# Expert sums kept token by token on top of the residual, with the gate rows spread before the router

**Trace summary.** One profiled execution on the slowest core, in us unless ns is written; L12 is line 12 of the kernel. 1 busy time (PEld: TensorE's weight loads), 2 busy tenths in 40 slices (PEclk: granted clock), 3 DMA queues, 4 the chain that ended last, 5 costly groups with the idle time before them and its releaser, 6 DMA issues.

```text
span 1830.3 us, 31874 instructions
## 1 busy us (share of the span) xinstructions
PE 1717.9 (94%) x14271; PEld 1063.5 (58%) x14271; DVE 632.0 (35%) x1021; ACT 518.7 (28%) x823; POOL 92.7 (5%) x106
## 2 busy tenths in 40 slices
PE   4999998999999899988999999999999899988997
PEld 2899986999898789987333423333333333423333
DVE  2487675444445568685300101111101011110112
ACT  2445543333333355542100111112111111111111
POOL 3020041000000010040000000000000000000000
PEclk8999998999999999997999999999999999999998
DMA  9364686677773544437477899999999999999990
GB/s 348 119 237 145 209 297 211 230 258 279 258 263 132 185 169 150 154 138 280 155 305 295 312 402 399 399 399 386 390 391 392 400 400 401 397 399 398 398 381 25
DMA packets 208340, 525.68 MB, mean 287 GB/s; under 512 B 5172, under 2 KB 11522, under 8 KB 201040
## 3 DMA queue, kind: packets, MB, share of 16 engines
q1 hardware_dynamic: 205952, 519.68, 76.1%
q0 software_dynamic: 2256, 4.01, 0.9%
HBM read 521.93 MB, written 1.74 MB: 286 GB/s over the span
## 4 chain that ended last, share of the span: by engine, by line
PE 77%; DMA 10%; DVE 6%; issue 2%; ACT 2%; POOL 1%; SPq 1%; POOLq 0%; DVEq 0%; ACTq 0%
PE ps L1961 12%; PE ps L2007 10%; PE ps L1539 10%; PE ps L1540 9%; PE ps L1541 9%; DMA raw<-in_w_e_gate_dram 6%; PE ps L1967 5%; PE ps L1948 5%; PE ps L1955 4%; PE ps L1545 3%; PE ps L2023 2%; DVE wlo L947 2%; PE ps L1603 2%; PE ps L1920 1%; DMA e_raw<-in_w_e_gate_dram 1%
## 5 line engine op out<-in xcount | busy, mean ns | idle before, releaser
L1539 PE MATMUL ps<-acts_hi,whi 128*128 128x256 f32 x1600 | 463.7, 290 | 18.4 <-DVE wlo L947 5.6
L1540 PE MATMUL ps<-acts_lo,whi 128*128 128x256 f32 x1600 | 455.0, 284 | 0.0
L1541 PE MATMUL ps<-acts_hi,wlo 128*128 128x256 f32 x1600 | 454.8, 284 | 0.0
L1539 PEld LDWEIGHTS ps<-acts_hi,whi 128*128 128x128 f32 x1600 | 309.0, 193 | 38.1 <-issue 24.8
L947 DVE TENSOR_TENSOR wlo<-raw,whi 128x1024 fp32r<-128x1024 f32 (+1 forms) x220 | 265.0, 1247 | 190.1 <-ACT whi L623 189.8
L1540 PEld LDWEIGHTS ps<-acts_lo,whi 128*128 128x128 f32 x1600 | 309.3, 193 | 0.8 <-issue 0.7
L1541 PEld LDWEIGHTS ps<-acts_hi,wlo 128*128 128x128 f32 x1600 | 309.2, 193 | 0.0
L623 ACT ACTIVATE whi<-raw 128x1024 fp32r<-128x1024 f32 (+1 forms) x220 | 219.7, 1050 | 83.1 <-DMA raw<-in_w_ff_gate_dram 32.9
L1955 PE MATMUL ps<-raw,KTt 128*32 128x512 f32 x384 | 167.5, 592 | 1.7 <-DMA raw<-in_w_e_gate_dram 1.7
L1499 DVE TENSOR_TENSOR big<-ps,big 96x512 f32<-96x512 f32 x28 | 19.2, 687 | 392.7 <-ACT big L872 392.7
L1961 PE MATMUL ps<-e_raw,KTt 128*32 128x512 f32 x1056 | 154.0, 592 | 0.0
(11 more groups left out here) (307 smaller groups left out, 2032.7 us busy)
## 6 DMA issues: line engine op xcount, KB each, us to landing
e_raw<-in_w_e_down_dram SPq DMA_DIRECT2D x40, 2048.0 KB, 19.0
raw<-in_w_e_up_dram SPq DMA_DIRECT2D x32, 2048.0 KB, 19.1
e_raw<-in_w_e_gate_dram SPq DMA_DIRECT2D x32, 2048.0 KB, 17.3
raw<-in_w_ada_dram SPq DMA_DIRECT2D x24, 2048.0 KB, 8.2
raw<-in_w_e_gate_dram SPq DMA_DIRECT2D x24, 2048.0 KB, 17.1
e_raw<-in_w_e_up_dram SPq DMA_DIRECT2D x24, 2048.0 KB, 19.1
raw<-in_w_in_dram SPq DMA_DIRECT2D x22, 2048.0 KB, 8.9
raw<-in_w_e_down_dram SPq DMA_DIRECT2D x16, 2048.0 KB, 19.0
```

Source lines behind the costliest of these rows:

```text
L1539: mm(out, a_hi, b_hi, start=start, stop=False, skip_group_check=shared)
L1540: mm(out, a_hi, b_lo, start=False, stop=False, skip_group_check=shared)
L1541: return mm(out, a_lo, b_hi, start=False, stop=stop, skip_group_check=shared)
```

**Timings so far.**

| what | us |
|---|---|
| measured, median of 3 runs | 1833.43 (1827.62 to 1835.29) |
| the profiled execution's own time | 1832.15 |
| its span | 1830.3 |
| TensorE busy | 1717.9 (94%) |
| VectorE busy | 632.0 (35%) |
| ScalarE busy | 518.7 (28%) |

**Task.**

```python
def moe_swiglu(h, w_router, w_g, w_u, w_d):
    t = h.reshape(-1, D_MODEL)
    top_v, top_i = lax.top_k((t @ w_router).astype(jnp.float32), TOP_K)      # top 2 of 8
    top_w = jax.nn.softmax(top_v, axis=-1)
    gate = jnp.sum(jax.nn.one_hot(top_i, N_EXPERTS) * top_w[..., None], axis=1)
    out = jnp.zeros_like(t)
    for e in range(N_EXPERTS):
        out = out + gate[:, e:e + 1] * swiglu(t, w_g[e], w_u[e], w_d[e])     # D_FF_E = 3584
    return out.reshape(shp)

    h2 = rmsnorm(x, P['g_norm2'][l]) * (1 + scale2) + shift2
    x = x + gate2 * moe_swiglu(h2, ...)        # gate2: one row of 1024 per token group
```

**Patch.** The residual x and the gate rows are brought to token rows before the router: TensorE turns xT (16 turns) and spreads gate2 over 128 partitions (16 products of a broadcast column with the identity), and ScalarE copies the eight banks to `acc` and `gate2`. The clearing of fT goes. A scatter now takes selT as the weights and gives tokens on partitions, in four products of 512 columns; the first two wait for the first half of y_tok alone (`y_first`). VectorE multiplies each bank by the gate rows in PSUM and adds it to `acc`. Behind the last item, each quarter of `acc` is stored when its sum is done; the closing modulation pass, turns and copies go. Some scratch tiles move, and two waits on earlier stores come in.

```diff
+RES_BANKS = (4, 5, 7, 6, 1, 3, 5, 7)
+def res_part(n):
+    return ((0, 0), (0, 1), (1, 0), (1, 1))[n % 4]
...
-        fT = big[:, 6144:8192].rearrange("p (k t) -> p k t", k=KT)
+        acc = big[:, 6144:8192].rearrange("p (g d) -> p g d", g=2)
...
+        gate2 = [x[:, :, :].rearrange("p s n -> p (s n)")[:, 0:D] for x in (KV, tokN)]
... (sync)
-            sp.wait_ge(fin_kept, 4)
-            sp.dma_start(y_prompt[0], xtok[:, 0, :]).then_inc(y_stored, 16)
-            sp.dma_start(y_sample[0], xtok[:, 1, :]).then_inc(y_stored, 16)
+            for r in range(4):
+                half = slice(512 * (r // 2), 512 * (r // 2) + 512)
+                sp.wait_ge(out_ready, r + 1)
+                sp.dma_start((y_prompt, y_sample)[r % 2][0, :, half], acc[:, r % 2, half]).then_inc(y_stored, 16)
... (gpsimd)
             pool.wait_ge(piece_used, 2 * (MIX[-1][-1] + 1))
-            pool.memset(fT, 0.0).then_inc(sum_cleared, 1)
             pool.dma_start(wr, w_router[0].rearrange("(k p) e -> p k e", p=P)).then_inc(router_in, 16)
... (scalar)
             norm_root(3)
+            act.wait_ge(stored, 64 * DEPTH)
+            for n, b in enumerate(RES_BANKS):
+                t, half = res_part(n)
+                dst = gate2[t] if n >= 4 else acc[:, t, :]
+                act.wait_ge(res_turned, n + 1)
+                act.activation(dst[:, 512 * half:512 * half + 512], ps[:, b, :], ACT.Copy).then_inc(res_kept, 1)
             act.wait_ge(hF_done, 16)
...
                 act.wait_ge(down_done, i * CHUNKS + CHUNKS)
+                act.activation(y_tok[0:rows, 0:512], ps[0:rows, B_Y, :], ACT.Copy).then_inc(y_first, 1)
                 if S == 4:
-                    act.activation(y_tok, flat2(ps[:, B_Y:B_Y + 2, :]), ACT.Copy).then_inc(y_kept, 1)
+                    act.activation(y_tok[0:rows, 512:1024], ps[0:rows, B_Y + 1, :], ACT.Copy).then_inc(y_kept, 1)
...
-            for b in range(4):
-                act.wait_ge(fin_t, b + 1)
-                act.activation(xtok[:, b // 2, 512 * (b % 2):512 * (b % 2) + 512], ps[:, b, :], ACT.Copy)\
-                    .then_inc(fin_kept, 1)
... (vector)
-            def add_scattered(i):
+            def add_scattered(i, done):
                 for r in range(4):
+                    half = slice(512 * (r // 2), 512 * (r // 2) + 512)
+                    part = acc[:, r % 2, half]
+                    gated = ps[:, SCATTER_BANKS[r], :]
                     dve.wait_ge(sc_fill, i * 4 + (r + 1))
-                    f = fT[:, 2 * r:2 * r + 2, :].rearrange("p a b -> p (a b)")
-                    tt(f, ps[:, SCATTER_BANKS[r], :], f, ALU.add).then_inc(item_added, 1)
+                    tt(gated, gated, gate2[r % 2][:, half], ALU.mult).then_inc(sc_gated, 1)
+                    dve.wait_ge(sc_gated, i * 4 + (r + 1))
+                    tt(part, gated, part, ALU.add).then_inc(done, 1)
...
-            add_scattered(last)
-            dve.wait_ge(item_added, last * 4 + 4)
-            for j in range(KT):
-                for g in range(2):
-                    r = xT[:, j, TOK * g:TOK * g + TOK]
-                    ins = stt(r, fT[:, j, TOK * g:TOK * g + TOK], modT[:, 1, 40 + j, g:g + 1], r, ALU.mult, ALU.add)
-            ins.then_inc(moe_done, 1)
+            add_scattered(last, out_ready)
... (tensor)
             stat(3)
+            for n, b in enumerate(RES_BANKS):
+                t, half = res_part(n)
+                if n >= 6:
+                    pe.wait_ge(res_kept, RES_BANKS.index(b) + 1)
+                for k in range(4 * half, 4 * half + 4):
+                    out = ps[:, b, P * (k % 4):P * (k % 4) + P]
+                    if n < 4:
+                        ins = turn(out, xT[:, k, tok(t)])
+                    else:
+                        ins = mm(out, modT[:, 1, 40 + k, t:t + 1].to_broadcast([P, P]), ident, start=True, stop=True)
+                ins.then_inc(res_turned, 1)
             pe.wait_ge(router_in, 32)
...
+                if p % 2 == 0:
+                    pe.wait_ge(res_kept, 4 if p == 0 else 8)
                 for g in range(2):
                     for k in (2 * p, 2 * p + 1):
                         ins = turn(ps[:, 4 + 2 * g + k // 4, P * (k % 4):P * (k % 4) + P], hF[:, k, tok(g)])
...
             def scatter(i, S):
                 rows = STRIP * S
-                pe.wait_ge(y_kept, i + 1)
+                pe.wait_ge(y_first, i + 1)
                 pe.wait_ge(selT_kept, i + 1)
                 for r in range(4):
-                    for jj in range(2):
-                        j = 2 * r + jj
-                        ins = mm(ps[:, SCATTER_BANKS[r], NT * jj:NT * jj + NT], y_tok[0:rows, P * j:P * j + P],
-                                 selT[0:rows, :], start=True, stop=True)
-                    ins.then_inc(sc_fill, 1)
+                    if r == 2:
+                        pe.wait_ge(y_kept, i + 1)
+                    mm(ps[:, SCATTER_BANKS[r], :], selT[0:rows, TOK * (r % 2):TOK * (r % 2) + TOK],
+                       y_tok[0:rows, 512 * (r // 2):512 * (r // 2) + 512], start=True, stop=True).then_inc(sc_fill, 1)
...
-            pe.wait_ge(moe_done, 1)
-            for b in range(4):
-                for k in range(4 * (b % 2), 4 * (b % 2) + 4):
-                    ins = turn(ps[:, b, P * (k % 4):P * (k % 4) + P], xT[:, k, tok(b // 2)])
-                ins.then_inc(fin_t, 1)
```

More of the change, by code:

```diff
@@ L350, in build @@
         ohk = qk[:, 1400:1400 + ITEMS * VIRT].rearrange("p (k e) -> p k e", k=ITEMS)
-        wide = KV[:, :, :].rearrange("p s n -> p (s n)")[:, 0:2 * ITEMS * VIRT].rearrange("p (t k e) -> p t k e", t=2, k=ITEMS)
+        wide = tokA[:, :, :].rearrange("p s n -> p (s n)")[:, 0:2 * ITEMS * VIRT]\
+            .rearrange("p (t k e) -> p t k e", t=2, k=ITEMS)
+        gate2 = [x[:, :, :].rearrange("p s n -> p (s n)")[:, 0:D] for x in (KV, tokN)]
         vals = qk[:, 740:740 + 6 * NEXP].rearrange("p (q t e) -> p q t e", q=3, t=2)
@@ L380, in build @@
          mask_done, pos_done, tab_done, staged, sel_done, selT_t, selT_kept, xe_t, xe_kept,
-         gate_done, up_done, part_done, up_parted, up_sum, e_hid, e_turn, e_kept, down_done, y_parted, y_kept, sc_fill, moe_done, fin_t,
-         fin_kept, pair_exp, item_added, sum_cleared, y_stored) = map(sem, (
+         gate_done, up_done, part_done, up_parted, up_sum, e_hid, e_turn, e_kept, down_done, y_parted, y_first, y_kept, sc_fill,
+         res_turned, res_kept, sc_gated, pair_exp, item_added, out_ready, y_stored) = map(sem, (
              "ff_act_done ff_hid_done ff_hi ff_lo ff_read lg_done h2_turned h2_kept "
              "mask_done pos_done tab_done staged sel_done selT_t selT_kept xe_t xe_kept "
-             "gate_done up_done part_done up_parted up_sum e_hid e_turn e_kept down_done y_parted y_kept sc_fill moe_done fin_t "
-             "fin_kept pair_exp item_added sum_cleared y_stored").split())
+             "gate_done up_done part_done up_parted up_sum e_hid e_turn e_kept down_done y_parted y_first y_kept sc_fill "
+             "res_turned res_kept sc_gated pair_exp item_added out_ready y_stored").split())
         def cols(w, l, a, n):
@@ L509, in _ @@
                 item_loads(e, i)
-            sp.wait_ge(fin_kept, 4)
-            sp.dma_start(y_prompt[0], xtok[:, 0, :]).then_inc(y_stored, 16)
-            sp.dma_start(y_sample[0], xtok[:, 1, :]).then_inc(y_stored, 16)
-            sp.wait_ge(y_stored, 32)
+            for r in range(4):
+                half = slice(512 * (r // 2), 512 * (r // 2) + 512)
+                sp.wait_ge(out_ready, r + 1)
+                sp.dma_start((y_prompt, y_sample)[r % 2][0, :, half], acc[:, r % 2, half]).then_inc(y_stored, 16)
+            sp.wait_ge(y_stored, 64)
             sp.wait_ge(stored, 64 * DEPTH)
@@ L905, in experts @@
                 act.wait_ge(down_done, i * CHUNKS + CHUNKS)
+                act.activation(y_tok[0:rows, 0:512], ps[0:rows, B_Y, :], ACT.Copy).then_inc(y_first, 1)
                 if S == 4:
-                    act.activation(y_tok, flat2(ps[:, B_Y:B_Y + 2, :]), ACT.Copy).then_inc(y_kept, 1)
+                    act.activation(y_tok[0:rows, 512:1024], ps[0:rows, B_Y + 1, :], ACT.Copy).then_inc(y_kept, 1)
                 else:
-                    ins = act.activation(y_tok[0:rows, 0:512], ps[0:rows, B_Y, :], ACT.Copy)
                     if S == 3:
@@ L1431, in column @@
                 return a.unsqueeze(2).to_broadcast([P, a.shape[1], NEXP])
+            dve.wait_ge(stored, 64 * DEPTH)
             link(stt(key, counts, 8.0, rconst(K_KEY, 8), ALU.mult, ALU.add))
@@ L1506, in experts @@
                     if ch == 0 and (not isinstance(i, int) or i):
-                        add_scattered(i - 1 if isinstance(i, int) else u + (OTHERS - 1))
+                        add_scattered(i - 1 if isinstance(i, int) else u + (OTHERS - 1), item_added)
                     if ch == E_SELECT and more is not None:
@@ L1514, in experts @@
                         .then_inc(y_kept, 1)
-            dve.wait_ge(sum_cleared, 1)
```

(1 more changed line is left out.)

**Predicted.** The prediction took the expert stage to alternate between the weight stream and TensorE, so gains come from the two ends: 10 us (tail) + 4 (head) = 14 off 1833.4, or 1819 us, range 1812 to 1827.

**Outcome.** Faster: a run takes 0.83% less time than it did.

The changed kernel took 1816.0 us, the median of four runs (1815.04 to 1819.76), against 1832.19 for the kernel before (1827.62 to 1835.29): a ratio of 0.9917, with a 95% interval of 0.9891 to 0.9944. The profiled execution took 1816.51 us, with a span of 1814.7 (before 1830.3).

What follows compares the result with a forecast made beforehand.

Steps and rivals of the forecast that it cites:

- the tail: From the last y to the end: modulation pass, turns of x and last copies go, 10 us less.
- the head: Routing ahead of the experts: new work fills TensorE's 5.75 us gap at the upper clock, logits 4 us sooner.
- The pace of the tail: Last scatter: VectorE sets the pace, 8 x 0.72 = 5.8 us, last store at about 1815.7 instead of 1825.9.
- The stores: End of the span: it ended 4.4 us after the stores were issued; no gain was forecast there.
- The carry to the end: Expert stage: a shift of the routing ahead should carry through to the end.
- The way to slower: Seven items: four more gating operations, 2.8 us, delay first down products; 19 us on against 14 off, 1839 us; slower 0.04.
- the earlier start alone: Rival for the last scatter waiting for all of y: only the start moves, tail grows 0.9 us at most; no chance given.

**Why the prediction was right, and which terms were off.**

The main cause of the measured gain is that the closing chain is gone from behind the last sum: the modulation pass (4.29 us), the turns of x on TensorE with the copies on ScalarE (4.3), and the storing of whole outputs only after them. With that chain and the whole stores put back behind the new sums, the chain's result unused, the kernel took 1826.79 us instead of 1816.0: 10.8 of the some 15 to 16 us went back. With the chain left out of the kernel before, and the output stored in quarters, 9.7 us came off by the ratio (0.9947); the medians, 1830.98 and 1819.43, lie 11.6 apart.

- **The direction and the size.** The prediction was 1819 us, 14 us off, in a range of 1812 to 1827. The time was 1816.0, and the ratio of 0.9917 takes 15.2 us off 1832.19. The sum had 10 us for the tail (from the first copy of the last expert's result y to the end) and 4 for the head (the routing ahead of the experts). They gave 12.2 and 1.5 to 3.1. One term was too small and one too large, so that their sum came so near is in part luck.
- **The pace of the tail.** The prediction let VectorE set the pace with eight operations, the first free to start when the sum of the last y is done, and put the last store 8.9 us after the first copy of y. The last sum ended, and its store could start, 8.81 us after (1803.44 to 1812.25); before, the stores were issued 19.15 us after it (1806.79 to 1825.94). This holds only because the scatter starts on half of y. With the scatter made to wait for all of it, TensorE stood idle for 3.25 us, its granted clock fell to 0.55, the four products took 6.75 us, and TensorE set the pace: the tail was 13.97 us instead of 11.26, in one trace. The Trainium skill ("TensorE: Matmul & The Clock Gate", Part 1: The HAM clock gate) says that the array runs at 1.2 GHz when idle and at 2.4 GHz once kept busy. By that rule, the traces of the tail agree: the same products ran at both levels, by the gap ahead of them (0.71 us or 3.25). Over the routing, below, the level fell with no gap.
- **The stores: a term that was left out.** The prediction kept the 4.4 us from the last store's issue to the end of the span as it was, and so had 10 us for the tail. It gave no reason why the stores in quarters would change nothing there. The stretch fell to 2.45 us, since three quarters of the output are stored while VectorE still adds. With two whole stores behind all the sums it was 4.4 again, in one trace. The missed term is 1.9 us, and the tail gave 12.25 (23.51 to 11.26) and not 10. The Trainium skill ("DMA: Bandwidth & Descriptors", Anatomy of one DMA — SWDGE (gpsimd) path) fits a transfer, for the GpSimd path, as a fixed 2.0 us and its bytes at 436 GB/s; an estimate from it is 2.6 us for the last 256 KB and 4.4 for 1 MB, taken as one transfer. These stores are issued by SyncE, the 1 MB as two of 512 KB. By that rule the traces agree: 2.45 and 4.4.
- **The head: a term that was too large.** The prediction had the new work fill a gap of 5.75 us on TensorE ahead of the router, keep the upper clock through all of the routing, and bring the router's logits 4 us sooner. The gap was filled and the logits came 2.7 us sooner, counted from the last norm's mean of squares (12.28 us instead of 15.00). The step that failed is the clock. It was kept for two of the four pairs of router products and turns, then fell to the lower level, and the granted clock was 0.70 over the 8 us, though TensorE had no gap and was busy for 7.84 of them. What was left at the experts' start hung on the first gather, whose end sets the head. It took 5.53 us before and 5.24 to 5.56 in three other traces with the new routing, and there the head was 3.1 us shorter (24.5 against 27.6). In the changed kernel's own trace it took 6.76 us, and the head was 1.5 us shorter (26.14).
- **What the head's gain is made of.** GpSimd's 1.80 us clear of the sums stood ahead of the router's loads. Put behind them in the kernel before, it brought the logits 1.4 us sooner (13.56 us instead of 15.00), though the whole kernel's single time did not fall (1829.30 beside 1829.26). The other half comes from the filled gap. With the spreading of the gate rows left out, TensorE did less and stood idle for 3.05 us, all four groups of turns ran at the lower clock, and the logits came 1.3 us later than in the changed kernel (13.55 against 12.28; 11.85 to 12.28 in four traces with the gate rows spread). Both halves rest on one trace each.
- **The carry to the end.** The prediction said that a shift of the routing carries through the items (one for each expert). From the first gathered tokens to the last y, eight traces took 930.3 to 931.2 us, with heads from 24.5 to 27.6, so it does within 0.9 us.
- **The way to slower.** The prediction feared that four more operations for each item, 2.8 us, would hold up the next item's first down products, for 19 us in all. They did not: the seven inner scatters cost nothing that shows in those 930 us (931.21 before, 930.65 after). Between 870 us and the last y the changed kernel's trace has no wait of TensorE on these sums; its long waits there are for weights (28.5 us in all, 31.1 before). That it is the second gate and up products that cover the four operations, as the prediction had it, fits this and was not tried by itself.

Of the 15.6 us between the two profiled executions, 12.25 come from the tail and 1.49 from the head. The other 1.86 are no effect of the change that the traces can tell: 1.30 us lie ahead of the mean of squares, which eight traces reached between 845.67 us (the kernel before without its chain) and 848.80 (the changed kernel without the gate rows), in no order of old and new; 0.56 us lie in the experts, within their spread.

**What to carry to other kernels.**

In a long kernel bound by its weight stream, look at what stands behind the last product: a layout change, a final modulation and a whole store were paid in full there (10.8 us), while the turns and gate rows in a gap ahead of the stream, and the gating beside it, cost nothing that shows (the experts took 930 to 931 us with either scatter). Keep the sum in the layout in which it is stored, start it from the residual, and store each part when it is done. Let TensorE begin on the half that is ready: it gave 2.7 us here, more than the 0.9 at most that was expected of the earlier start alone, because behind the longer wait its granted clock was 0.55 and not 1.00.

**What the runs showed that was not expected.**

- Work added in a gap made the stretch behind it faster. With 16 more products of 128 columns the router's logits came 1.3 us sooner (12.28 us instead of 13.55), since TensorE stayed at its upper clock level for the first half of the routing.
- The clock also fell with no gap: over router products of 8 columns and turns of 128, TensorE was busy for 7.84 of 8 us and was granted 0.70. What in that stream let it fall was not tried.
- The time of an otherwise equal stretch at a change of level moved by a microsecond or so from run to run: the last scatter of the kernel before took 6.53 us in one execution and 5.41 in another with an untouched tail, after the same gap of 3.24 us.
